# Writing the order of ScalarE and VectorE in the keys' stage anew in an eight-core encoder layer

## The chip, the cores and the metric

The kernel is one launch on all eight cores of one Trainium2 chip. The metric is the device time of the slowest core, in microseconds. Before the change it is 361.45 us, the median of three runs (360.65 to 362.19). No core talks to another: each computes 128 of the 1024 output rows.

## The reference, cut to what matters

One layer of a streaming encoder, batch 1, 1024 tokens, width 1024, in float32. Only the first part bears on the change, and in it the keys and the gates:

```python
proj = rmsnorm(x, norm_mix_g) @ w_in          # split into gq, gk, gv, glr, gg, rq, rk, rv, rg
log_a = log_sigmoid(glr @ gla_w_gate + gla_b_gate) / 16
bcum = cumsum(log_a within a chunk of 64)
contrib = (kc * exp(b_last - bcum))^T @ vc    # state that a chunk hands on, group A
...                                           # group B: fixed decay per head, keys rotated
h = x + mixer(...); h = h + cross_attention(...); h = h + squared_relu_mlp(...)
out = rmsnorm(h, final_norm_g)
```

## The kernel before, in words

**Who computes what.** A core owns one tile of 128 rows and needs the state that all earlier rows leave behind. It therefore computes keys and gates of eight tiles of 128 rows: tile 0 is its own, tiles 1 to 7 are those before it. Everything after that (queries, values, cross-attention, the feed-forward part) is for its own rows alone.

**Precision.** Each product of float32 matrices is made of three TensorE matmuls (`three`, lines 1407 to 1409). An operand is split into a rounded part (`_hi`, made by ScalarE with a copy to fp32r) and the rest (`_lo`, made by VectorE as a difference, in the place of the raw data). TensorE needs both parts of both operands. So each piece of data goes the way DMA, ScalarE, VectorE, TensorE.

**Weights** come in units of 128x2048 floats (1 MB), numbered from 2 to 63. ScalarE's `split_to(end)` (lines 614 to 627) rounds the units up to `end`, VectorE's `lo_to(end)` (1003 to 1014) makes their lower parts. A slot is loaded again when TensorE has used what was in it: SyncE waits for that in `load_unit` (517 to 533).

**The keys' stage**, the place of the change. TensorE takes the tiles one after another (1500 to 1515). For tile n it makes the keys (`keys`, 48 matmuls), and between them small steps for the tile before: `turn_glr(n-1)` (1436, a transpose of 16 gate inputs), `gates(n-1)` (1446, line 1450) and, for tiles 3 and 4, `exponents(n-2)` (1453, lines 1459 and 1463) after two eighths of the keys. From tile 4 on, `own_products(n-2)` follows, 12 matmuls of the own rows with weight unit n-2, and then `exponents(n-1)`. Before a tile, `tile_ready(n)` (1479) waits for both parts of the tile and for buffers.

For each tile ScalarE has to do: `xt_hi_of` (641, round the tile, `xt_hi`), `row_norm` (705, sum of squares of the rows and the reciprocal root, five small instructions behind one wide one), `glr_of` (659, copy the gate inputs), `gate_ln` (648, Abs, Exp, Ln of the gates, `ln_t`), `key_decay` (668, `ee`), `k2_hi_of` (676, the rounded part of the decayed keys, in the trace `k_hi`) and one unit's rounding. VectorE has: `glr_t_of` (1060), `xt_lo_of` (1038), `log_gate` (1043, `la`), `gate_sum` (1052), `decayed_keys` (1080), `split_keys_lo` (498) and one unit's lower part.

The own rows are used twice, first as they are (keys of tile 0) and later scaled with the norm's gains (queries and the like). So they are loaded a second time into `own_x` (line 567), and split again, scaled: `scaled_hi` (714, eight pieces of 128 columns, tile `a_hi`) and `scaled_lo` (1029, eight pieces, `own_x_lo`). `own_products(2)` is the first to need them.

**What sets the order.** Each engine runs its instructions in the order in which they are written, and stands at the first one whose wait has not ended. ScalarE's order in this stage is the loop of lines 728 to 753, VectorE's that of 1113 to 1134, SyncE's (one DMA queue, served in order) that of 561 to 571. There is no scheduler.

Of the kernel before, what the change touches and what calls it, by code (L numbers as in the profile page):

```python
# [16 lines left out]
ALU = mybir.AluOpType  # L17
# [7 lines left out]
P = 128  # L25
D = 1024
SEQ = 1024
KT = D // P
# [113 lines left out]
U_LAG = 2  # L142
# [26 lines left out]
def build(nc, xt_in, xr_in, x_in, mem_in, w_in, wk_in, wg_in, consts_in, rope_in, gains_in, gfin_in, out):  # L169
    with ExitStack() as ctx:  # L170
# [345 lines left out]
        def _(sp):  # L516
# [23 lines left out]
            def load_rows(n):  # L540
                sp.dma_start(xr_raw[:, n - 1, :], xr_in[n - 1, :, :]).then_inc(xr_loaded[n - 1], 16)
# [19 lines left out]
            for n in range(XT_SLOTS + 1, TILES):  # L561
                if n == XT_SLOTS + 1:
                    load_rows(XT_SLOTS)
                load_xt(n)
                if n == XT_SLOTS + 1:
                    sp.wait_ge(k_done, 1)
                    sp.dma_start(own_x[:, :], xt_in[0, :, :]).then_inc(own_reloaded, 16)
                    load_unit(U_Q)
                load_rows(n)
                if XT_SLOTS + 1 < n < TILES:  # L570
                    load_unit(U_Q + n - XT_SLOTS - 1)
# [34 lines left out]
        def _(act):  # L606
# [107 lines left out]
            def scaled_hi():  # L714

                act.wait_ge(own_reloaded, 16)
                act.wait_ge(k_done, 1)
                for kt in range(KT):
                    c = slice(kt * P, (kt + 1) * P)
                    last = copy(a0_hi[:, c], own_x[:, c], gains[:, G_MIX + kt:G_MIX + kt + 1])  # L720
                last.then_inc(scaled_hi_ready, 1)

# [5 lines left out]
            for n in range(TILES):  # L728
                if n == U_Q + 1 + U_LAG + 1:
                    project(0, q_own[:, :])  # L730
                if n >= 1:
                    gate_ln(n - 1)
                if n >= 3:
                    k2_hi_of(n - 2)
                if n == TILES - 2:
                    xf_hi_of(0)
                glr_of(n)
                if n == 0:
                    xt_hi_of(2)

                if n == TILES - 1:
                    project(1, gate[:, 0:512])
                if n >= 2:
                    key_decay(n - 1)
                if n == TILES - 1:
                    xf_hi_of(1)
                if n == 2:
                    scaled_hi()
                split_to(min(n + 1, U_VG))
                if 1 <= n < TILES - 2:  # L750
                    xt_hi_of(n + 2)
                if n + 1 < TILES:
                    row_norm(n + 1)
# [235 lines left out]
        def _(dve):  # L989
# [38 lines left out]

            def scaled_lo():

                dve.wait_ge(scaled_hi_ready, 1)
                for kt in range(KT):
                    c = slice(kt * P, (kt + 1) * P)
                    last = V.scalar_tensor_tensor(a0_lo[:, c], own_x[:, c], gains[:, G_MIX + kt:G_MIX + kt + 1],  # L1034
                                                  a0_hi[:, c].bitcast(F32), ALU.mult, ALU.subtract)
                last.then_inc(scaled_lo_ready, 1)
# [76 lines left out]
            for n in range(TILES):  # L1113
                if n >= 1:
                    glr_t_of(n - 1)
                if 1 <= n <= 3:
                    xt_lo_of(n + 1)
                if n == 1:
                    dve.wait_ge(tables_loaded, 32)
                if n >= 4:  # L1120
                    split_keys_lo(dve, V, n - 3)
                if n == 2 or n >= 4:
                    decayed_keys(n - 2)
                if n >= 1:
                    log_gate(n - 1)
                if n >= 3:
                    gate_sum(n - 1)
                if n == 2:
                    decayed_keys(1)
                if 4 <= n < TILES - 1:  # L1130
                    xt_lo_of(n + 1)
                if n == 3:
                    scaled_lo()
                lo_to(n)
            split_xf_lo(dve, V, 0)
# [827 lines left out]
```

## Time and profile before

| what | value |
|---|---|
| median of three runs | 361.45 us |
| the profiled execution | 361.42 us |
| its span on the slowest core (7) | 359.6 us |
| spans of the eight cores | 355.8 to 359.6 us |
| TensorE busy, core 7 | 339.1 us (94%) |
| VectorE, ScalarE busy | 250.3 us (70%), 232.7 us (65%) |
| bytes read, mean rate | 78.52 MB, 220 GB/s over the span |
| granted TensorE clock, mean | 0.997 of full |

The span goes from the first to the last instruction of a core; what lies around it (1.8 us here) belongs to the time but is not shown. All figures below are from core 7, the slowest. TensorE's busy time counts each matmul from its start to a modelled end, and matmuls overlap, so the distance from one start to the next tells more than a duration. `x8` stands for eight instructions in a row, merged; what stands in brackets is the engine's idle time before the row and what ended it.

### The profile page before, as it was taken

The numbers are of one execution on the slowest core, as the hardware profiler recorded it, in microseconds if no ns is written. First come the engines' busy times: TensorE is split into PE (matmuls) and PEld (weight loads), VectorE is DVE, ScalarE is ACT, GpSimd is POOL, SyncE is SP. The second block draws the span as 40 slices with busy tenths as digits, with TensorE's granted clock in tenths as the row PEclk, the third lists the DMA queues.
The fourth block names the chain that finished last, engine by engine and source line by source line (L and its number), as shares of the span: only waits on it lengthen the run. The fifth ranks groups of instructions, "written<-read, shape, count | busy, mean of one in ns | idle before, by whom it ended". The sixth has DMA issues, their size and how long they took to land.

```text
span 359.6 us, 4835 instructions; the slowest of 8 cores (355.8 to 359.6 us)
## 1 busy us (share of the span) xinstructions
PE 339.1 (94%) x1872; PEld 287.5 (80%) x1872; DVE 250.3 (70%) x294; ACT 232.7 (65%) x336; POOL 9.6 (3%) x11
## 2 busy tenths in 40 slices
PE   0699889999999999999999999999999999999993
PEld 0699778898788888987999888888778888888882
DVE  1534287768578972864769858597797997977743
ACT  3557886676457643525668458476689977987722
POOL 0000000000000004500000000000000000000000
PEclk9999999999999999999999999999999999999998
DMA  7996977334930003055489995993999999999601
GB/s 151 311 315 209 312 269 235 117 104 124 323 151 2 1 0 118 12 223 233 179 256 299 310 347 188 285 358 125 299 310 342 347 334 352 337 301 347 243 1 58
DMA packets 13463, 79.36 MB, mean 221 GB/s; under 512 B 1632, under 2 KB 1792, under 8 KB 5376
## 3 DMA queue, kind: packets, MB, share of 16 engines
q1 hardware_dynamic: 13296, 79.03, 66.8%
q8 instruction: 15, 0.25, 0.2%
q14 instruction: 8, 0.07, 0.1%
q10 hardware_dynamic: 144, 0.02, 0.0%
HBM read 78.52 MB, written 0.52 MB: 220 GB/s over the span
## 4 chain that ended last, share of the span: by engine, by line
PE 90%; ACT 3%; DMA 3%; DVE 1%; issue 1%; SPq 0%; DVEq 0%; ACTq 0%
PE ps L1407 28%; PE ps L1409 27%; PE ps L1408 27%; PE ps L1567 3%; DMA w_raw<-wk_in 3%; PE ps L1450 1%; PE ps L1624 1%; PE ps L1628 1%; PE ps L1459 1%; ACT w_hi L612 1%; ACT a_hi L612 1%; DVE own_x_lo L1034 1%; PE ps L1463 1%; PE ps L1602 1%; PE ps L1615 0%
## 5 line engine op out<-in xcount | busy, mean ns | idle before, releaser
L1014 DVE TENSOR_TENSOR w_raw_lo<-w_raw,w_hi 128x2048 fp32r<-128x2048 f32 x61 | 137.4, 2284 | 14.4 <-ACT w_hi L612 14.4
L612 ACT ACTIVATE w_hi<-w_raw 128x2048 fp32r<-128x2048 f32 x62 | 116.5, 1908 | 9.3 <-DMA w_raw<-w_in 9.2
L1407 PE MATMUL ps<-w_hi,a_hi 128*128 128x512 f32 (+1 forms) x232 | 92.5, 399 | 11.4 <-DVE w_raw_lo L1107 11.1
L1408 PE MATMUL ps<-w_raw_lo,a_hi 128*128 128x512 f32 (+1 forms) x232 | 90.5, 390 | 0.0
L1407 PEld LDWEIGHTS ps<-w_hi,a_hi 128*128 128x128 f32 x232 | 44.6, 192 | 21.8 <-issue 10.3
L1409 PE MATMUL ps<-w_hi,own_x_lo 128*128 128x512 f32 (+2 forms) x136 | 52.9, 389 | 0.0
L1408 PEld LDWEIGHTS ps<-w_raw_lo,a_hi 128*128 128x128 f32 x232 | 44.8, 193 | 8.3
L1409 PE MATMUL ps<-w_hi,a_lo 128*128 128x512 f32 x96 | 37.7, 393 | 0.0
L1407 PE MATMUL ps<-w_hi,xt_hi 128*128 128x272 f32 x112 | 34.6, 309 | 1.6 <-issue 1.6
L1408 PE MATMUL ps<-w_raw_lo,xt_hi 128*128 128x272 f32 x112 | 32.3, 288 | 0.0
L1409 PE MATMUL ps<-w_hi,xt_raw_lo 128*128 128x272 f32 x112 | 32.2, 288 | 0.0
L1409 PEld LDWEIGHTS ps<-w_hi,own_x_lo 128*128 128x128 f32 x136 | 26.7, 196 | 5.4
L1407 PEld LDWEIGHTS ps<-w_hi,xt_hi 128*128 128x128 f32 x112 | 21.7, 194 | 4.2 <-issue 4.1
L1407 PE MATMUL ps<-k_hi,xf_hi 128*128 128x512 f32 x56 | 22.5, 402 | 0.0
L1409 PE MATMUL ps<-k_hi,xr_raw_lo 128*128 128x512 f32 x56 | 21.9, 390 | 0.0
L1408 PE MATMUL ps<-k_lo,xf_hi 128*128 128x512 f32 x56 | 21.9, 390 | 0.0
L1408 PEld LDWEIGHTS ps<-w_raw_lo,xt_hi 128*128 128x128 f32 x112 | 21.7, 194 | 0.1
L1409 PEld LDWEIGHTS ps<-w_hi,xt_raw_lo 128*128 128x128 f32 x112 | 21.6, 193 | 0.0
L1409 PEld LDWEIGHTS ps<-w_hi,a_lo 128*128 128x128 f32 x96 | 18.0, 188 | 4.2
L612 ACT ACTIVATE a_hi<-ps 128x512 fp32r<-128x512 f32 x14 | 8.3, 594 | 19.8 <-PE ps L1567 19.8
L1407 PE MATMUL ps<-mem_hi,w_hi 128*128 128x256 f32 x64 | 18.5, 288 | 0.0
L1409 PE MATMUL ps<-mem_hi,w_raw_lo 128*128 128x256 f32 x64 | 18.0, 281 | 0.0
(210 smaller groups left out, 534.8 us busy)
## 6 DMA issues: line engine op xcount, KB each, us to landing
w_raw<-w_in SPq DMA_DIRECT2D x62, 1024.0 KB, 11.8
xt_raw<-xt_in SPq DMA_DIRECT2D x7, 512.0 KB, 7.2
xr_raw<-xr_in SPq DMA_DIRECT2D x7, 512.0 KB, 10.6
w_raw<-wk_in SPq DMA_DIRECT2D x3, 528.0 KB, 12.2
mem_raw<-mem_in SPq DMA_DIRECT2D x1, 1024.0 KB, 5.1
w_raw<-wk_in SPq DMA_DIRECT2D x2, 264.0 KB, 6.7
own_x<-xt_in SPq DMA_DIRECT2D x2, 256.0 KB, 5.4
h<-x_in SPq DMA_DIRECT2D x1, 512.0 KB, 11.5
```

The costliest lines, as they stand in the source:

```text
L612: return A.activation(dst, src, ACT.Copy, scale=scale)
L1014: V.tensor_tensor(lo_of(u), raw_of(u), hi_of(u).bitcast(F32), ALU.subtract).then_inc(w_lo_ready, 1)
L1034: last = V.scalar_tensor_tensor(a0_lo[:, c], own_x[:, c], gains[:, G_MIX + kt:G_MIX + kt + 1], a0_hi[:, c].bitcast(F32), ALU.mult, ALU.sub ...
L1407: T.matmul(dst, a_hi, b_hi, start=start, stop=False)
L1408: T.matmul(dst, a_hi, b_lo, start=False, stop=False)
L1409: return T.matmul(dst, a_lo, b_hi, start=False, stop=stop)
L1450: T.matmul(ps[:, GATE_BANK, 0:GK_COLS], glr_t[0:GATE_ROWS, n % 2, :], wg[0:GATE_ROWS, :], start=True, stop=True).then_inc(z_done, 1)
L1459: last = T.matmul(dst, mixer_table(C_SUF, P), la_of(n), start=True, stop=n == 1)
L1463: last = T.matmul(dst, ones[:, :], la_sum[:, (n - 1) % 2, :], start=False, stop=True)
L1567: last = T.transpose(ps[:, bank, (col + b) * P:(col + b + 1) * P], src[:, b * P:(b + 1) * P], ident)
L1602: last = T.matmul(ps[:, bank, b * 2 * DV:(b + 1) * 2 * DV], src[0:CHUNK, b * P:(b + 1) * P], v_own[0:CHUNK, c:c + 2 * DV], start=True, sto ...
L1624: T.matmul(ps[:, bank, c], at[:, g * HEADS + hd, :], v_own[:, g * 512 + hd * DV:g * 512 + (hd + 1) * DV], start=True, stop=False, skip_gro ...
```

## The change

ScalarE's loop over the tiles is written anew. The rounding of a tile (`xt_hi_of`) stands ahead of a weight unit's rounding, ahead of `row_norm` and, for tile 4, ahead of `key_decay(1)`; a weight unit's rounding (`split_to`) comes last in a pass, behind `row_norm` and, from the pass of tile 2 on, behind `gate_ln`, which moves from the next pass's beginning into this one; the own queries' copy (`project(0)`) comes one pass earlier, and the first piece of rows for the turned keys (`xf_hi_of(0)`) stands behind `key_decay(5)` and no longer ahead of `glr_of(6)`. The own rows' scaled rounding (`scaled_hi`) leaves ScalarE: VectorE makes it, eight `tensor_scalar` between `xt_lo_of(4)` and `log_gate(2)`. VectorE's other pieces keep their order but for two: from tile 5 on `xt_lo_of` stands ahead of `log_gate`, and the first piece of rows for the turned keys (`split_xf_lo(0)`) stands ahead of unit 6's lower part. SyncE issues the second load of the own rows as soon as tile 0's keys are done, ahead of the load of tile 4.

```diff
--- before.py
+++ after.py
@@ -561,10 +561,10 @@
             for n in range(XT_SLOTS + 1, TILES):
                 if n == XT_SLOTS + 1:
                     load_rows(XT_SLOTS)
+                    sp.wait_ge(k_done, 1)
+                    sp.dma_start(own_x[:, :], xt_in[0, :, :]).then_inc(own_reloaded, 16)
                 load_xt(n)
                 if n == XT_SLOTS + 1:
-                    sp.wait_ge(k_done, 1)
-                    sp.dma_start(own_x[:, :], xt_in[0, :, :]).then_inc(own_reloaded, 16)
                     load_unit(U_Q)
@@ -711,46 +711,46 @@
-            def scaled_hi():
-
-                act.wait_ge(own_reloaded, 16)
-                act.wait_ge(k_done, 1)
-                for kt in range(KT):
-                    c = slice(kt * P, (kt + 1) * P)
-                    last = copy(a0_hi[:, c], own_x[:, c], gains[:, G_MIX + kt:G_MIX + kt + 1])
-                last.then_inc(scaled_hi_ready, 1)
-
...
-            for n in range(TILES):
-                if n == U_Q + 1 + U_LAG + 1:
-                    project(0, q_own[:, :])
-                if n >= 1:
-                    gate_ln(n - 1)
-                if n >= 3:
-                    k2_hi_of(n - 2)
-                if n == TILES - 2:
-                    xf_hi_of(0)
+            for n in range(2):
+                if n:
+                    gate_ln(0)
                 glr_of(n)
                 if n == 0:
                     xt_hi_of(2)
-
+                if n == 1:
+                    xt_hi_of(3)
+                row_norm(n + 1)
+            gate_ln(1)
+            glr_of(2)
+            xt_hi_of(4)
+            key_decay(1)
+            row_norm(3)
+            gate_ln(2)
+            split_to(3)
+            for n in range(3, TILES):
+                k2_hi_of(n - 2)
+                glr_of(n)
+                if n == U_Q + U_LAG + 1:
+                    project(0, q_own[:, :])
                 if n == TILES - 1:
                     project(1, gate[:, 0:512])
-                if n >= 2:
-                    key_decay(n - 1)
+                key_decay(n - 1)
+                if n == TILES - 2:
+                    xf_hi_of(0)
+                if n < TILES - 2:
+                    xt_hi_of(n + 2)
+                if n < TILES - 1:
+                    row_norm(n + 1)
                 if n == TILES - 1:
                     xf_hi_of(1)
-                if n == 2:
-                    scaled_hi()
+                if n < TILES - 1:
+                    gate_ln(n)
                 split_to(min(n + 1, U_VG))
-                if 1 <= n < TILES - 2:
-                    xt_hi_of(n + 2)
-                if n + 1 < TILES:
-                    row_norm(n + 1)
@@ -1026,6 +1026,15 @@
+            def scaled_hi():
+
+                dve.wait_ge(own_reloaded, 16)
+                dve.wait_ge(k_done, 1)
+                for kt in range(KT):
+                    c = slice(kt * P, (kt + 1) * P)
+                    last = V.tensor_scalar(a0_hi[:, c], own_x[:, c], gains[:, G_MIX + kt:G_MIX + kt + 1], None, ALU.mult)
+                last.then_inc(scaled_hi_ready, 1)
+
@@ -1110,29 +1119,36 @@
...
+            glr_t_of(2)
+            xt_lo_of(4)
+            scaled_hi()
+            log_gate(2)
+            gate_sum(2)
+            scaled_lo()
+            lo_to(3)
+            for n in range(4, TILES):
+                glr_t_of(n - 1)
+                split_keys_lo(dve, V, n - 3)
+                decayed_keys(n - 2)
+                if n < TILES - 1:
                     xt_lo_of(n + 1)
-                if n == 3:
-                    scaled_lo()
+                log_gate(n - 1)
+                gate_sum(n - 1)
+                if n == TILES - 1:
+                    split_xf_lo(dve, V, 0)
                 lo_to(n)
-            split_xf_lo(dve, V, 0)
```

How the instructions of ScalarE stand from the gate inputs of tile 2 on (`glr`), before:

```order
L612 ACTIVATE glr<-ps,rstd 128x16
L673 ACTIVATE ee<-ps 128x256
L612 ACTIVATE a_hi<-own_x,gains 128x128 x8
L612 ACTIVATE w_hi<-w_raw 128x2048
L612 ACTIVATE xt_hi<-xt_raw 128x1024
L708 ACTIVATE gate,stat<-xr_raw 128x1024
```

and from the same row on with the change:

```order
L612 ACTIVATE glr<-ps,rstd 128x16
L612 ACTIVATE xt_hi<-xt_raw 128x1024
L673 ACTIVATE ee<-ps 128x256
L708 ACTIVATE gate,stat<-xr_raw 128x1024
L630 ACTIVATE rstd<-stat,consts 128x1
L631 ACTIVATE rstd<-rstd 128x1
L711 ACTIVATE kdr<-rstd 128x1
L612 ACTIVATE kdr<-consts,kdr 128x4
L655 ACTIVATE ln_t<-ps 128x256
L656 ACTIVATE ln_t<-ln_t 128x256
L657 ACTIVATE ln_t<-ln_t 128x256
L612 ACTIVATE w_hi<-w_raw 128x2048
```

Tile 4's rounding (`xt_hi`) is now second and not fifth, the eight scaled roundings (`a_hi`) are gone, and unit 2's rounding (`w_hi`) is last.

VectorE from the turned gate inputs of tile 2 (`glr_t`) to those of tile 3, before:

```order
L1065 COPY glr_t<-ps 32x128
L1041 TENSOR_TENSOR xt_raw_lo<-xt_raw,xt_hi 128x1024
L1049 SCALAR_TENSOR_TENSOR la<-ps,ln_t 128x256
L1058 TENSOR_TENSOR la_sum<-la_sum,la 128x256
L1034 SCALAR_TENSOR_TENSOR own_x_lo<-own_x,gains,a_hi 128x128 x8
L1014 TENSOR_TENSOR w_raw_lo<-w_raw,w_hi 128x2048
L1065 COPY glr_t<-ps 32x128
```

and with the change:

```order
L1074 COPY glr_t<-ps 32x128
L1050 TENSOR_TENSOR xt_raw_lo<-xt_raw,xt_hi 128x1024
L1035 TENSOR_SCALAR a_hi<-own_x,gains 128x128 x8
L1058 SCALAR_TENSOR_TENSOR la<-ps,ln_t 128x256
L1067 TENSOR_TENSOR la_sum<-la_sum,la 128x256
L1043 SCALAR_TENSOR_TENSOR own_x_lo<-own_x,gains,a_hi 128x128 x8
L1014 TENSOR_TENSOR w_raw_lo<-w_raw,w_hi 128x2048
L1074 COPY glr_t<-ps 32x128
```

The eight scaled roundings are put in between tile 4's lower part and `la`; nothing else moves here.

## Rows read from the trace of the kernel before

**Rows 1.** What TensorE waited for, longest first (us in total, times, longest).

```profile
PE ps L1407 <- DVE w_raw_lo L1107: 11.1, 3, 8.4
```

**Rows 2.** TensorE in order of time, around tile 4 (start us, us, instruction).

```profile
39.72 0.69 PE L1450 MATMUL ps<-wg,glr_t 32*128 32x256 f32 x2
...
41.79 0.28 PE L1409 MATMUL ps<-w_hi,xt_raw_lo 128*128 128x256 f32 x1
43.64 0.36 PE L1407 MATMUL ps<-w_hi,xt_hi 128*128 128x272 f32 x1 [1.56 <-issue]
...
45.05 0.28 PE L1409 MATMUL ps<-w_hi,xt_raw_lo 128*128 128x256 f32 x1
46.13 0.70 PE L1459 MATMUL ps<-la,tables 128*128 128x256 f32 x2 [0.80 <-DVE la L1049]
...
49.99 0.28 PE L1409 MATMUL ps<-w_hi,xt_raw_lo 128*128 128x256 f32 x1
51.08 0.69 PE L1450 MATMUL ps<-wg,glr_t 32*128 32x256 f32 x2 [0.82 <-DVE glr_t L1065]
```

**Rows 3.** TensorE, the same place one tile later.

```profile
60.54 0.28 PE L1409 MATMUL ps<-w_hi,xt_raw_lo 128*128 128x256 f32 x1
60.75 0.69 PE L1450 MATMUL ps<-wg,glr_t 32*128 32x256 f32 x2
```

**Rows 4.** ScalarE in order of time, the passes of tiles 2 and 3.

```profile
36.81 0.39 ACT L673 ACTIVATE ee<-ps 128x256 f32<-128x256 f32 x1 [1.61 <-PE ps L1459]
37.09 2.44 ACT L612 ACTIVATE a_hi<-own_x,gains 128x128 fp32r<-128x128 f32 x8
...
41.24 1.04 ACT L612 ACTIVATE xt_hi<-xt_raw 128x1024 fp32r<-128x1024 f32 x1
42.18 1.04 ACT L708 ACTIVATE gate<-xr_raw 128x1024 f32<-128x1024 f32 x1
...
44.35 0.37 ACT L655 ACTIVATE ln_t<-ps 128x256 f32<-128x256 f32 x1
...
45.20 0.42 ACT L657 ACTIVATE ln_t<-ln_t 128x256 f32<-128x256 f32 x1
```

**Rows 5.** VectorE in order of time: tile 4's lower part to `glr_t`, and a later `tensor_scalar`.

```profile
42.31 1.23 DVE L1041 TENSOR_TENSOR xt_raw_lo<-xt_raw,xt_hi 128x1024 fp32r<-128x1024 f32 x1 [3.65 <-ACT xt_hi L612]
45.65 0.42 DVE L1049 SCALAR_TENSOR_TENSOR la<-ps,ln_t 128x256 f32<-128x256 f32 x1 [2.12 <-ACT ln_t L657]
...
46.45 2.19 DVE L1034 SCALAR_TENSOR_TENSOR own_x_lo<-own_x,gains,a_hi 128x128 fp32r<-128x128 f32 x8
48.56 2.28 DVE L1014 TENSOR_TENSOR w_raw_lo<-w_raw,w_hi 128x2048 fp32r<-128x2048 f32 x1
50.76 0.27 DVE L1065 COPY glr_t<-ps 32x128 f32<-32x128 f32 x1
...
175.94 0.48 DVE L1237 TENSOR_SCALAR diag<-consts,stat 128x128 f32<-128x128 f32 x2
```

**Rows 6.** SyncE's issue of the second load of the own rows (start us, us).

```profile
28.52 0.56 SPq L567 DMA_DIRECT2D own_x<-xt_in  x1
```

**Rows 7.** The same load among the DMA issues: size, us from issue to landing.

```profile
own_x<-xt_in SPq DMA_DIRECT2D x1, 512.0 KB, 6.6
```

**Rows 8.** TensorE at the end of the stage: gates of tile 6, first product of unit 6.

```profile
81.55 0.69 PE L1450 MATMUL ps<-wg,glr_t 32*128 32x256 f32 x2
...
89.51 0.39 PE L1407 MATMUL ps<-w_hi,a_hi 128*128 128x512 f32 x1
```

**Rows 9.** What SyncE's weight loads waited for (us in total, times, longest).

```profile
SPq L533 <- PE ps L1409: 189.6, 39, 14.2
```

**Rows 10.** Feed-forward part: stretch; TensorE, its loads, VectorE, ScalarE, GpSimd; clock, DMA, GB/s.

```profile
260.00:300.00 40.00, 39.80 (x180) 31.93 (x179) 36.67 (x28) 35.83 (x35) 0.00 (x0) 1.00 1.00 334
```

**Rows 11.** In order of time near the end: unit 62's rounding, unit 61's first product.

```profile
335.69 1.92 ACT L612 ACTIVATE w_hi<-w_raw 128x2048 fp32r<-128x2048 f32 x1 [0.54 <-DMA w_raw<-w_in]
...
345.22 0.48 PE L1407 MATMUL ps<-w_hi,a_hi 128*128 128x512 f32 x1
```

More of the change, by code:

```diff
@@ L1112, in _ @@
             dve.wait_ge(consts_loaded, 16)
-            for n in range(TILES):
+            for n in range(3):
                 if n >= 1:
                     glr_t_of(n - 1)
-                if 1 <= n <= 3:
                     xt_lo_of(n + 1)
@@ L1119, in _ @@
                     dve.wait_ge(tables_loaded, 32)
[L1120 to L1123, printed above, removed]
+                if n == 2:
+                    decayed_keys(0)
                 if n >= 1:
                     log_gate(n - 1)
-                if n >= 3:
-                    gate_sum(n - 1)
                 if n == 2:
                     decayed_keys(1)
-                if 4 <= n < TILES - 1:
+            glr_t_of(2)
[10 more added lines that the diff above has]
+                if n < TILES - 1:
                     xt_lo_of(n + 1)
-                if n == 3:
-                    scaled_lo()
+                log_gate(n - 1)
+                gate_sum(n - 1)
+                if n == TILES - 1:
+                    split_xf_lo(dve, V, 0)
                 lo_to(n)
-            split_xf_lo(dve, V, 0)
             split_keys_lo(dve, V, TILES - 3)
```

## The prediction

> **What bounds the kernel now.** I read the page's engine lines first, then TensorE's waits, then its instructions in order of time around the longest waits, then ScalarE and VectorE in the same stretch, then the DMA issues, and at last the end of the kernel, where the weights come in fastest.
>
> TensorE is busy for 339.1 of 359.6 us, so a gain can only come from the 20.5 us in which it stands, or from the tail. 11.1 us of them lie at the very start, where it waits for the first key weights [rows 1]; the change touches nothing there, since ScalarE's order differs only after `glr_of(2)`. The next three are all within ten microseconds, in tile 4 [rows 2]: 1.56 us before the first product of the tile, 0.80 us before `exponents(2)`, 0.82 us before `gates(3)`. After these the waits view has no entry for TensorE at all. So the three gaps are what the change can win.
>
> How long is each really? The idle time in brackets is counted from a modelled end, so I take distances from start to start. Between 43.64 and 45.05 eleven steps of the keys take 1.41 us, 0.13 us each [rows 2]. Gap one is 43.64 less 41.79, 1.85, less 0.13: 1.72 us. Gap two is 46.13 less 45.05, 1.08, less 0.13: 0.95 us. Gap three is 51.08 less 49.99, 1.09, less the 0.21 us that the same step takes one tile later without a wait [rows 3]: 0.88 us. Together **3.55 us**.
>
> Why do they stand there? Gap one is called "issue", but it ends with VectorE's lower part of tile 4, which starts at 42.31, takes 1.23 us and had itself stood idle for 3.65 us until ScalarE had rounded tile 4 (41.24, 1.04 us) [rows 4, 5]. ScalarE had that rounding behind eight scaled roundings of the own rows (2.44 us from 37.09) and behind a weight unit's. Gap two waits for `la`, made at 45.65, right after ScalarE's logarithm at 45.20 [rows 4, 5]: ScalarE was late there too, by the same work. Gap three waits for `glr_t`, which stood on VectorE behind `la`, the scaled lower parts and unit 2's lower part, without a pause from 45.65 to 50.76 [rows 5]. One delay on ScalarE, handed on three times.
>
> **The change, part by part.** I place the new order on the old durations.
>
> Tile 4's rounding. ScalarE was idle for 1.61 us before 36.81, so it is free from 35.20 [rows 4]. The rounding goes in there if tile 4 has landed. The second load of the own rows now goes ahead of tile 4 on the one queue, so tile 4 can at worst land where the second of the two landed before: 28.52 plus 6.6 is 35.1 [rows 6, 7]. So the rounding runs from 35.20 to 36.24, and `ee` keeps its place at 36.81: cost nothing, covered by the idle time. VectorE is free from 42.31 less 3.65, 38.66, and then has the tile's lower part done at 39.89. TensorE wants it at 41.79 plus 0.13, 41.92: 2.0 us in hand. Gap one goes.
>
> The scaled roundings on VectorE. The trace has no `tensor_scalar` of this kind in this place. The nearest row is the pair of 128x128 `tensor_scalar` at 175.94: 0.48 us for both. Merged rows hold the tail of their last instruction: the eight two-source pieces of 46.45 take 2.19 us but only 2.11 to the next start, a tail of 0.08. Less that, the pair gives 0.20 us from one start to the next [rows 5]. The lower bound is that; the upper one is ScalarE's own, 2.44 us for eight, 0.31 each [rows 4]; between them lie the two-source pieces, 0.26 each. I take 0.20, since it is the same instruction and size on the same engine: eight from 39.89 end at 41.5. By the upper bound they end at 42.3.
>
> `la`. `gates(2)` ends at 39.72 plus 0.69, 40.41 [rows 2]. ScalarE has by then finished `row_norm(3)`, which takes 44.35 less 42.18, 2.17 us, and now follows `ee` at 37.09, so it ends at 39.26. The three gate functions take 45.20 plus 0.42 less 44.35, 1.27 us [rows 4], from 40.45 to 41.72. `la` runs from 41.77 to 42.19. TensorE comes to `exponents(2)` at 41.92 plus 1.41 plus 0.13, 43.46: 1.3 us in hand. Gap two goes, and by the upper bound of the roundings it goes too (42.3 plus 0.42 is 42.7).
>
> `glr_t`. From `la` to the scaled lower parts 0.80 us, these 2.11 us, unit 2's lower part 2.20 us, all from start to start [rows 5]: 41.77, 42.57, 44.68, 46.88, and `glr_t` is done at 47.15. Unit 2's rounding, behind the gate functions, takes 1.92 us [rows 11] and is done at 43.6, before VectorE comes to it. TensorE comes to `gates(3)` at 43.46 plus 3.86 (46.13 to 49.99) plus 0.21 [rows 2, 3], 47.53. That is **0.3 us in hand**, the thinnest place of the change. By the upper bound of the roundings `glr_t` is ready at 47.7 and 0.2 us of gap three stay.
>
> What is late next? The weight units are now rounded behind `row_norm` and the gate functions. The latest is unit 6. Its `gates(6)` moves from 81.55 to 78.00 and ends at 78.69 [rows 8]; the gate functions end at 80.0, the rounding at 81.9. VectorE has `la` and its sum done at 80.85, then a piece of rows for the turned keys, at most as long as a tile's 1.23 us, then unit 6's lower part, 2.28 us: 84.4. TensorE wants it at 89.51 less 3.55, 85.96 [rows 8]: 1.6 us in hand. The three engines do the same work as before but for eight instructions, and no DMA is added; so the rest of the stage costs nothing.
>
> Does the rest of the kernel keep the 3.55 us? 39 of SyncE's weight loads wait for a TensorE instruction, 189.6 us in sum [rows 9]: the loads are released by TensorE's progress and move up with it, and so does what waits for them. Nothing downstream hangs on a fixed time.
>
> **The sum.** 361.42 for the profiled execution less 3.55 is **357.9 us**. That execution lies 0.03 us from the median of the three runs, so I set it against 361.45 without a correction: a ratio of 0.990.
>
> **The rivals.**
>
> A: a piece of a gap stays (358.3 to 359.4). The thin place is `glr_t`; the eight roundings have from 39.89 to 41.77, 0.235 us each, and every 0.1 us above that puts 0.8 us on VectorE's chain, of which 0.3 is free. Or tile 4 lands later than 35.1, since its load now has another ahead of it: its rounding would end at 36.24 without that, 0.57 us ahead of `ee`, and beyond these `ee` is late, which TensorE waits for. For it: 0.3 us is little. Against it: the nearest row gives 0.20. A stall of 0.4 to 1.5 us remains; 359.0 at its middle.
>
> B: the weights pace the end and the gain is given back (359.7 to 361.4). For it: between 260 and 300 us the DMA engines are full, at 334 GB/s [rows 10], 3.14 us for a unit of 1.049 MB, and ScalarE waits 0.54 us for unit 62 [rows 11]. Against it: TensorE is busy for 39.80 of these 40 us, so it isn't waiting, and it has much in hand at the end. Unit 62 has landed at 335.69; 1.92 and 2.28 us later both parts are there, at 339.9. TensorE begins unit 61 at 345.22 [rows 11] and unit 62 twelve products after it. Even if the whole stream stood still, TensorE 3.55 us earlier would still find it. If it did pace the end, the time would be 361.4. The page HBM Reference of the Trainium skill (section Specifications (TRN2)) has two cores share a domain of memory with some 358 GB/s for each, by which a unit takes at least 2.93 us, an estimate from that figure; the row's 334 GB/s agrees with it. By that rule alone a full stream can't be hurried, and the kernel would stay at 361.4.
>
> C: slower. The scaled rounding writes fp32r, which the pair at 175.94 doesn't; were it much dearer on VectorE, it would stand ahead of `la`. The gain is used up when eight pieces exceed 0.235 each by 0.3 plus 3.55 us, at 0.72 us each; at 1.0 each the time is 361.42 less 3.55 plus 6.12 less 0.33, 363.7 us. Against it: three times any row of that size, ScalarE's included.
>
> **How the numbers follow.** The forecast, all three gaps gone, has 0.78. A has 0.12, B 0.07, C 0.03. A measurement of this kernel can tell about 0.5% from no change, 1.8 us, so faster means below 359.6. That is the forecast and nearly all of A: 0.89. Within 0.5%: B and the rest of A, 0.08. Slower: C, 0.03. The range: the forecast's own spread is some 0.6 us to either side, since three runs of before lie between 360.65 and 362.19; upwards it takes in A to 359.4. So 357.2 to 359.4, and B and C are left out.
>
> **What would show it.** In the profile after: no idle time of TensorE over 0.2 us between 40 and 55 us; `gates(3)` at about 47.5 and no wait for `la`; tile 4's rounding ahead of `ee` at about 35.2; eight `tensor_scalar` of 0.20 us each from 39.9; `ee` still near 36.8; `gates(4)` at about 57.2 where it was at 60.75 [rows 3]; unit 6's lower part done before 86; the span near 356.1. The forecast is wrong if TensorE waits for `glr_t` or `xt_raw_lo` in tile 4, if a wait of over 0.5 us shows anywhere later, or if the distance from tile 5 to the end of the span has grown.

## The result

| | before | with the change |
|---|---|---|
| median of 4 and 4 runs | 361.36 us (360.65 to 362.19) | 357.31 us (355.92 to 357.60) |
| ratio, 95% interval | | 0.988 (0.9846 to 0.9913) |
| profiled execution: time, span of its slowest core | 361.42 us, 359.6 us (core 7) | 357.60 us, 355.7 us (core 6) |
| TensorE, VectorE, ScalarE busy | 339.1, 250.3, 232.7 us | 338.0, 253.2, 230.7 us |

The change is faster, by more than this kernel's measurement needs. The forecast, 357.9 us, is a ratio of 0.990 and lies in the interval. But the ratio's middle, 0.988, is 357.1 us on the basis of 361.45 and lies just under the low end of my range, 357.2: the gain is larger than the range allowed.

First the waits view of TensorE in the profile after (us in total, times, longest):

```profile
PE ps L1423 <- DVE w_raw_lo L1116: 11.3, 2, 8.5
```

This answers to [rows 1] and is the only entry. The three that stood beside it before, `issue` 1.6, `glr_t` 0.8 and `la` 0.8, are gone. Next, TensorE in order of time (start us, us, instruction), where L1466 are the gates, L1475 the exponents, L1423 to L1425 the products:

```profile
39.40 0.69 PE L1466 MATMUL ps<-wg,glr_t 32*128 32x256 f32 x2
...
41.59 0.28 PE L1423 MATMUL ps<-w_hi,xt_hi 128*128 128x272 f32 x1
...
42.92 0.28 PE L1425 MATMUL ps<-w_hi,xt_raw_lo 128*128 128x256 f32 x1
43.05 0.60 PE L1475 MATMUL ps<-la,tables 128*128 128x256 f32 x2
...
47.01 0.69 PE L1466 MATMUL ps<-wg,glr_t 32*128 32x256 f32 x2
```
```profile
56.68 0.69 PE L1466 MATMUL ps<-wg,glr_t 32*128 32x256 f32 x2
```

From `gates(2)` to `gates(3)` it is 7.61 us; before it was 11.36 (51.08 less 39.72 [rows 2]). The difference, 3.75, is the same to 0.02 us on every core but core 3, whose clock fell before, and 0.20 more than the three gaps, 3.55. Of that, 0.18 can be read: TensorE's first steps behind a wait take longer. The twelve products that start at 41.59 take 1.33 us to the start of the twelfth, and took 1.41 behind gap one; the pair of exponents takes 0.60 us, and took 0.70 behind gap two [rows 2]. What ended the gaps is seen on ScalarE:

```profile
34.60 0.27 ACT L612 ACTIVATE glr<-ps,rstd 128x16 f32<-128x16 f32 x1 [0.38 <-PE ps L1425]
34.78 1.05 ACT L612 ACTIVATE xt_hi<-xt_raw 128x1024 fp32r<-128x1024 f32 x1
36.49 0.39 ACT L673 ACTIVATE ee<-ps 128x256 f32<-128x256 f32 x1 [0.66 <-PE ps L1475]
36.77 1.05 ACT L708 ACTIVATE gate<-xr_raw 128x1024 f32<-128x1024 f32 x1
...
40.13 0.39 ACT L655 ACTIVATE ln_t<-ps 128x256 f32<-128x256 f32 x1 [1.09 <-PE ps L1466]
...
41.32 1.90 ACT L612 ACTIVATE w_hi<-w_raw 128x2048 fp32r<-128x2048 f32 x1
```

and on VectorE:

```profile
38.27 1.20 DVE L1050 TENSOR_TENSOR xt_raw_lo<-xt_raw,xt_hi 128x1024 fp32r<-128x1024 f32 x1
39.40 1.64 DVE L1035 TENSOR_SCALAR a_hi<-own_x,gains 128x128 fp32r<-128x128 f32 x8
41.45 0.42 DVE L1058 SCALAR_TENSOR_TENSOR la<-ps,ln_t 128x256 f32<-128x256 f32 x1 [0.41 <-ACT ln_t L657]
...
42.25 2.18 DVE L1043 SCALAR_TENSOR_TENSOR own_x_lo<-own_x,gains,a_hi 128x128 fp32r<-128x128 f32 x8
44.35 2.28 DVE L1014 TENSOR_TENSOR w_raw_lo<-w_raw,w_hi 128x2048 fp32r<-128x2048 f32 x1
46.55 0.27 DVE L1074 COPY glr_t<-ps 32x128 f32<-32x128 f32 x1
...
81.34 2.29 DVE L1014 TENSOR_TENSOR w_raw_lo<-w_raw,w_hi 128x2048 fp32r<-128x2048 f32 x1
```

Tile 4's rounding fills the time in which ScalarE had stood idle before `ee`: of 1.61 us [rows 4], 0.66 are left. The eight scaled roundings take 1.64 us on VectorE where ScalarE took 2.44. `la` starts 0.03 us behind ScalarE's last gate function, and ScalarE itself now waits for `gates(2)` (1.09 us), not the other way round.

**A measure that leaves out the start.** The kernel's first 35 us hold a wait for the first key weights, and what they last differs from core to core and from run to run. In the trace of before, on its slowest core, ScalarE's copy of tile 2's gate inputs starts here:

```profile
34.93 0.27 ACT L612 ACTIVATE glr<-ps,rstd 128x16 f32<-128x16 f32 x1 [0.38 <-PE ps L1409]
```

Over the eight cores of that execution it starts at 31.6 to 34.9 us, over those of the profile after at 32.6 to 34.6. No instruction's order differs before it on the engines; only the queue issues the own rows earlier. So I take for each core the time from this copy to the end of its span, called "the rest" in the expectations. Before it is 324.17 to 325.04 us, median **324.70**; with the change 320.97 to 321.27, median **321.11**: 3.59 us less. The cores differ by a few tenths in it, where whole spans differ by 2 to 4 us.

Most of these tenths lie behind TensorE's last matmul, where the last small steps and the store of the output take 6.3 to 7.0 us, with or without the change. Up to the start of that matmul the rest is steadier. On the slowest cores, before and after:

```profile
353.32 0.40 PE L1409 MATMUL ps<-w_hi,a_lo 128*128 128x512 f32 x1
```
```profile
349.25 0.40 PE L1425 MATMUL ps<-w_hi,a_lo 128*128 128x512 f32 x1
```

From the copy that is 318.39 and 314.65 us. Over the cores it is 318.34 to 318.40 before (317.89 on core 0), median 318.38, and 314.57 to 314.66 with the change, median 314.64: **3.74 us** less. This is the size of the effect; 3.59 is the same with the tail's scatter in it.

Gaps of TensorE are given below from start to start, less what the same step takes without a wait: 0.12 or 0.13 us for a product or for the exponents of tile 4, 0.21 for the gates, 0.23 for the exponents of tile 5.

### The profile page after: what moved, and what is told of

It reads as the page before. It is cut to its first block, busy times and chain, and to the rows that moved or that the text cites. A ratio compares the mean times of both kernels' runs of the same rounds, so it can differ in the third digit from the quotient of the medians.

```text
span 355.7 us, 4835 instructions; the slowest of 8 cores (353.6 to 355.7 us)
## 1 busy us (share of the span) xinstructions
PE 338.0 (95%) x1872; PEld 287.1 (81%) x1872; DVE 253.2 (71%) x302; ACT 230.7 (65%) x328; POOL 9.6 (3%) x11
## 4 chain that ended last, share of the span: by engine, by line
PE 95%; DMA 3%; ACT 1%; DVE 0%; SPq 0%; issue 0%; DVEq 0%; ACTq 0%
PE ps L1423 29%; PE ps L1425 28%; PE ps L1424 28%; PE ps L1583 3%; DMA w_raw<-wk_in 3%; PE ps L1466 1%; PE ps L1640 1%; PE ps L1475 1%; PE ps L1644 1%; PE ps L1479 1%; PE ps L1618 1%; PE ps L1631 0%; PE ps L1459 0%; SPq L546 0%; DVE w_raw_lo L1116 0%
## 5 line engine op out<-in xcount | busy, mean ns | idle before, releaser
L1423 PE MATMUL ps<-w_hi,a_hi 128*128 128x512 f32 (+1 forms) x232 | 92.3, 398 | 11.6 <-DVE w_raw_lo L1116 11.3
L1423 PEld LDWEIGHTS ps<-w_hi,a_hi 128*128 128x128 f32 x232 | 44.6, 192 | 21.8 <-issue 10.4
L1425 PE MATMUL ps<-w_hi,own_x_lo 128*128 128x512 f32 (+2 forms) x136 | 52.9, 389 | 0.0
L1425 PE MATMUL ps<-w_hi,a_lo 128*128 128x512 f32 x96 | 37.7, 393 | 0.0
L1423 PE MATMUL ps<-w_hi,xt_hi 128*128 128x272 f32 x112 | 34.4, 308 | 0.0
L1425 PE MATMUL ps<-w_hi,xt_raw_lo 128*128 128x272 f32 x112 | 32.2, 288 | 0.0
L1425 PEld LDWEIGHTS ps<-w_hi,own_x_lo 128*128 128x128 f32 x136 | 26.7, 196 | 5.3
L1423 PEld LDWEIGHTS ps<-w_hi,xt_hi 128*128 128x128 f32 x112 | 21.7, 194 | 2.5 <-issue 2.3
L1423 PE MATMUL ps<-k_hi,xf_hi 128*128 128x512 f32 x56 | 22.5, 402 | 0.0
L1425 PE MATMUL ps<-k_hi,xr_raw_lo 128*128 128x512 f32 x56 | 21.9, 390 | 0.0
L1425 PEld LDWEIGHTS ps<-w_hi,xt_raw_lo 128*128 128x128 f32 x112 | 21.5, 192 | 0.0
L1425 PEld LDWEIGHTS ps<-w_hi,a_lo 128*128 128x128 f32 x96 | 18.0, 188 | 4.2
L1423 PE MATMUL ps<-mem_hi,w_hi 128*128 128x256 f32 x64 | 18.5, 288 | 0.0
L1425 PE MATMUL ps<-mem_hi,w_raw_lo 128*128 128x256 f32 x64 | 18.0, 281 | 0.0
```

The lines of the kernel that those rows point to most:

```text
L1423: T.matmul(dst, a_hi, b_hi, start=start, stop=False)
L1425: return T.matmul(dst, a_lo, b_hi, start=False, stop=stop)
```

## The experiments

Theory: the gain is the three gaps, one delay of ScalarE's handed on. It needs tile 4's rounding early, the scaled roundings off ScalarE, and the gate functions ahead of the weight unit. Rivals: the queue's new order does it; one of the moves does all of it; VectorE pays for what ScalarE is spared.

**The comparison again**, the changed kernel without an edit, in five rounds.

> The changed kernel once more, in five rounds. My theory: the change takes exactly the three gaps of tile 4, 3.6 us, out of the part behind the copy of tile 2's gate inputs on ScalarE (from there to the end 324.7 us before, 321.1 after, median of the eight cores), and the rest of the 4.05 us between the medians is chance in the first 34 us, where each core waits for its first key weights. Then this run gives a ratio of 0.990 (0.988 to 0.992), about 357.8, and again 321.1 us behind that copy. Rival: something in the change shortens the beginning as well; then the ratio stays near 0.988 and the copy of tile 2's gate inputs comes earlier, by some 0.5 us at the slowest core, than in the profiles of before.

Measured: 356.94 us (356.56 to 357.83, 4 runs) against 360.59 (360.43 to 362.12, 7 runs), ratio 0.9886 (0.9859 to 0.9913), and the rest is 320.99. The medians are 3.65 us apart, where those of the first comparison were 4.05; the middles of the ratios are 4.1 and 4.3 us on the basis of 361.45. The rival, a shorter beginning, does not show: on the slowest core the copy of the gate inputs starts at 35.06 us here, at 34.93 in the profile before. The mean span over all eight cores is 357.84 us in the 7 runs and 354.15 in the 4, 3.7 us apart, like the 3.74.

So 3.7 us is what a core gains; the comparisons' middles are somewhat above it. One source of more is on record for the slowest core. In three of the ten executions of the kernel before whose cores are listed, one core has a mean granted clock of 0.987 where the others have 0.993 to 0.999, and it is each time the slowest, by 0.1, 0.7 and 1.7 us. In the eight executions with the change no core is below 0.994. A core whose clock falls behind a pause makes the kernel before slower still (last section). How much of the 0.4 to 0.6 us this is, and how much is chance, is open.

**Only the queue's part.** The kernel before, with the second load of the own rows ahead of tile 4's.

```diff
                     load_rows(XT_SLOTS)
-                load_xt(n)
-                if n == XT_SLOTS + 1:
                     sp.wait_ge(k_done, 1)
                     sp.dma_start(own_x[:, :], xt_in[0, :, :]).then_inc(own_reloaded, 16)
+                load_xt(n)
```

> The kernel before with SyncE's new order alone: the second load of the own rows ahead of tile 4's. My theory: this load was never waited for, so 324.7 us remain behind the copy of tile 2's gate inputs and all three gaps of tile 4 (1.7, 0.95, 0.9 us). Rival (the load of unit 2 lands earlier and helps): up to 0.5 us less.

Measured: the rest 324.83 (324.67 to 325.41), all three gaps as before. Alone it is worth nothing.

**The reverse**: the whole change, but the queue as it was before.

> The whole change but for its part in the queue: the second load of the own rows stays behind tile 4's load, as before. Tells whether the engines' new order needs it. My theory: it doesn't. Tile 4's rounding then reads a tile that has landed a little earlier, and the scaled roundings, which VectorE comes to only at about 39, read own rows that land about 35: no wait of TensorE, the rest (per core, from ScalarE's copy of tile 2's gate inputs to the span's end) 321.1 us, as with the whole change. Rival: the own rows land late behind the tile's half megabyte and VectorE waits for them, with la behind: a wait for the load on VectorE before the scaled roundings and the rest 321.5 or more.

Measured: the rest 321.11, no gap on any core. The engines' new order doesn't need the queue's, and the rival falls.

**Only tile 4's rounding ahead of ScalarE's scaled roundings.**

```diff
                 if n == 2:
+                    xt_hi_of(4)
                     scaled_hi()
                 split_to(min(n + 1, U_VG))
-                if 1 <= n < TILES - 2:
+                if 1 <= n < TILES - 2 and n != 2:
                     xt_hi_of(n + 2)
```

> The kernel before with one call moved: tile 4 rounded ahead of the scaled roundings, which stay on ScalarE. My theory: the three gaps are one delay of ScalarE, handed on. Gap one goes, but the gate functions are as late as before, so gap two grows by what gap one was, to 2.5 to 2.6 us, and gap three stays at 0.9: 324.7 us behind the copy, no gain at all. Rival (each gap is its own delay): gap one goes and the others stay, 323.0 us.

Measured: 361.89 us for its one run, the rest 325.38 (324.80 to 326.84). Gap one goes, and gap two grows to 2.75 to 2.78 us: TensorE comes to `la` earlier, and `la` comes no earlier. On core 2 nothing more happened, and the rest is 324.80: no gain, as expected. What I had not expected is that on the seven others TensorE's granted clock fell to half near the end of that pause (from 0.7 us before it to 1.1 us behind it) and the rest is above 324.7. Windows of core 0 (stretch, its length; PE, PEld, DVE, ACT, POOL busy; granted clock, DMA share, GB/s):

```profile
42.00:43.00 1.00, 0.31 (x3) 0.10 (x1) 0.00 (x0) 0.87 (x6) 0.00 (x0) 1.00 1.09 328
43.00:44.00 1.00, 0.00 (x0) 0.00 (x0) 0.00 (x0) 0.94 (x4) 0.00 (x0) 1.00 0.90 246
44.00:45.00 1.00, 0.09 (x1) 0.09 (x1) 0.54 (x2) 1.00 (x3) 0.00 (x0) 0.82 0.92 315
45.00:46.00 1.00, 1.00 (x3) 0.82 (x4) 1.00 (x4) 0.08 (x1) 0.00 (x0) 0.50 0.97 344
46.00:47.00 1.00, 1.00 (x4) 0.82 (x3) 1.00 (x5) 0.00 (x0) 0.00 (x0) 0.50 1.12 340
```

and what TensorE waited for on that core, where gap one has gone into gap two, and gap three is hidden because TensorE is slow on its way to it:

```profile
PE ps L1460 <- DVE la L1050: 2.6, 1, 2.6
```

**Only the scaled roundings to VectorE**, ahead of `log_gate(2)`; ScalarE else as before.

```diff
-                if n == 2:
-                    scaled_hi()
                 split_to(min(n + 1, U_VG))
...
                     decayed_keys(n - 2)
+                if n == 3:
+                    scaled_hi()
```

> The kernel before with the scaled roundings on VectorE, ScalarE's order else as it was (unit 2's rounding still ahead of tile 4's). My theory: ScalarE is relieved of 2.4 us but then stands at unit 2's landing, and tile 4 behind it: between 0.6 and 1.8 us are won, by how early unit 2 lands on a core, and gap three stays at 0.9 us. 322.9 to 324.1 us behind the copy. Rival (the scaled roundings were the whole delay): 2.4 us or more are won, 322.3 or less.

Measured: 360.32 us for its one run, the rest 323.92 (322.37 to 324.50); core 0 has no gap one, but 0.55 and 0.89 us for gaps two and three and a new one of 0.64 before tile 5's products resume; core 7 has 1.31, 0.95 and 0.88. It gives 0.8 us, and not the same on each core.

**Both of these moves**, the weight unit still ahead of row_norm and the gate functions.

```diff
                 if n == 2:
-                    scaled_hi()
+                    xt_hi_of(4)
                 split_to(min(n + 1, U_VG))
-                if 1 <= n < TILES - 2:
+                if 1 <= n < TILES - 2 and n != 2:
                     xt_hi_of(n + 2)
...
+                if n == 3:
+                    scaled_hi()
```

> The kernel before with two edits: the scaled roundings on VectorE, and tile 4's rounding ahead of weight unit 2's; row_norm and the gate functions stay behind the unit, in every pass. Alone, the first left the rest at 323.9 and the second at 325.4 (before 324.7). Tells whether the two together are enough. My theory: they aren't, since row_norm(3) and the gate functions wait behind unit 2, and unit 2's rounding for its landing, which differs from core to core: gap one gone on all cores, before exponents(2) 0.2 to 1.0 us left, before gates(3) about 1.0, the rest 322.9 to 323.3. Rival 1: both together free enough of ScalarE and all gaps go, the rest 321.1 to 321.5. Rival 2: the weight unit lands so late that more is lost than the estimate says, as with only pass 2 changed, where ScalarE stood up to 3.1 us before unit 4 and the rest was 324.5: over 323.8.

Measured: the rest 323.75 (322.37 to 324.22), above what I expected and just short of rival 2. Gap one is gone everywhere; before `exponents(2)` 0.42 to 1.67 us stay, before `gates(3)` 0.85 to 0.90, and on five cores 0.3 to 0.8 come new in tile 5. Core 3 shows why the cores differ, on ScalarE:

```profile
37.24 1.92 ACT L612 ACTIVATE w_hi<-w_raw 128x2048 fp32r<-128x2048 f32 x1 [1.12 <-DMA w_raw<-w_in]
39.06 1.04 ACT L708 ACTIVATE gate<-xr_raw 128x1024 f32<-128x1024 f32 x1
```

Free earlier, ScalarE comes to the weight unit before that has landed, and everything behind it waits for the load.

**Only the pass of tile 2 in the new order**; the later passes keep the old one.

```diff
-                if n >= 1:
+                if n >= 1 and n != 3:
                     gate_ln(n - 1)
...
+                if n == 2:
+                    xt_hi_of(4)
...
-                    scaled_hi()
+                    row_norm(3)
+                    gate_ln(2)
                 split_to(min(n + 1, U_VG))
...
```

(At their old places tile 4's rounding and `row_norm(3)` are left out; VectorE's scaled roundings as in the run above.)

> The kernel before, with the new order in the pass of tile 2 alone (tile 4's rounding ahead, row_norm and the gate functions ahead of the weight unit, scaled roundings on VectorE); from tile 3 on both engines keep the old order, where the weight unit stands ahead of the tile's rounding and of row_norm. Tells whether the rewriting of the later passes matters. My theory: it does, since the old order puts unit 4's rounding of 1.9 us ahead of the next tile's: the three gaps go from tile 4, but la of the next tile comes 0.9 to 1.3 us late and tile 5's lower part about 0.9 us late on most cores; the rest 322.5 to 323.3. Rival: the later passes' order is of no account, since they had no wait before: the rest 321.1, as with the whole change.

Measured: 361.16 us for its one run, the rest 324.50 (322.96 to 325.86). By the median that is as good as nothing gained: worse than I expected, the mechanism right and its size wrong. The three gaps are gone from tile 4, but in tile 5 TensorE waits 1.1 to 2.5 us for `la` and 0.75 for the tile's lower part. Core 0, ScalarE, and last VectorE's `la`:

```profile
46.00 1.92 ACT L612 ACTIVATE w_hi<-w_raw 128x2048 fp32r<-128x2048 f32 x1 [3.11 <-DMA w_raw<-w_in]
...
47.82 1.04 ACT L612 ACTIVATE xt_hi<-xt_raw 128x1024 fp32r<-128x1024 f32 x1
48.76 1.04 ACT L708 ACTIVATE gate<-xr_raw 128x1024 f32<-128x1024 f32 x1
...
52.22 0.42 DVE L1052 SCALAR_TENSOR_TENSOR la<-ps,ln_t 128x256 f32<-128x256 f32 x1 [4.36 <-ACT ln_t L657]
```

I had counted the unit's rounding, 1.9 us, and not ScalarE's wait for its landing, 1.92 to 3.25 us over the cores. In the changed kernel the next unit is rounded behind tile 5's rounding and the gate functions, at 48.93, and without a wait. So the rewriting of the later passes, which looked needless in a profile without waits there, keeps the gain. On cores 0, 2, 4 and 6, where the pause was 2.3 to 2.5 us, the granted clock then fell to half for some 3.4 us, and the rest is 325.35 to 325.86, nothing gained; on the other four, with the clock at full, it is 322.96 to 323.66, 1.9 to 2.6 us above the whole change. Which part of the later rewriting matters (ScalarE's, or VectorE's with `xt_lo_of` ahead of `log_gate`) wasn't tried.

**The scaled roundings back on ScalarE**, in the new order, between `key_decay(1)` and `row_norm(3)`.

```diff
             key_decay(1)
+            scaled_hi()
             row_norm(3)
             gate_ln(2)
...
```

> The whole change but for one part: the scaled roundings stay on ScalarE, there placed between key_decay(1) and row_norm(3), behind ee. Tells what the move to VectorE is worth once the order is new. My theory: ScalarE has 2.44 us more before gates' functions: it reaches them at about 41.8 instead of 40.45, la is ready at 43.5, about when TensorE wants it, and VectorE's three pieces behind it end at 48.5, so glr_t is late by some 0.9 us. One gap of 0.8 to 1.1 us before gates(3), the rest about 322.0 (321.8 to 322.6). Rival: the order on ScalarE alone does all of it, and the move to VectorE is worth nothing: the rest 321.1. Rival 2: both gaps two and three return in full, the rest 323 or more.

Measured: 358.11 us for its one run, the rest 321.94 (321.88 to 322.17), one gap of 0.86 to 0.89 us before `gates(3)`. As expected. To TensorE's last matmul it is 315.60 us: the order is worth 2.78 us of the 3.74, VectorE's part on top of it 0.96.

**The scaled roundings made twice, three and four times** on VectorE, the whole change else.

```diff
+                made = 0
...
-                for kt in range(KT):
+                for kt in 2 * [*range(KT)]:
...
+                    made += 1
+                    if kt == KT - 1 and made < 2 * KT:
+                        chain.done(last)
```

> The kernel with the whole change, but VectorE makes the eight scaled roundings of the own rows twice in a row (sixteen instructions, one wait for completion between; the result is the same). Measured per core from ScalarE's copy of tile 2's gate inputs to the span's end: 324.7 us before the change, 321.1 with it. My theory: a piece costs 0.20 us on VectorE, the second eight 1.6 us and some 0.1 for the wait; la is late by little or nothing (it had 1.3 us in hand), and glr_t, which had 0.3 in hand, makes TensorE wait some 0.9 to 1.2 us before gates(3). So one gap of about 1.0 us comes back, none at exponents(2) over 0.3, and the rest is about 322.0 (321.8 to 322.5). Rival 1: VectorE's chain had far more in hand than 0.3 us: no gap, the rest 321.1. Rival 2: the pieces are dear because of what they write: each over 0.3, a gap over 2 us and two places of waiting, the rest over 323.

> The whole change with the eight scaled roundings made three times. Twice gave one gap of 0.97 us before gates(3) and the rest 322.2; four times gave 3.46 us before exponents(2) and 0.97 before gates(3), the rest 325.4 on four cores, and on the other four about 1.8 more, since the granted clock fell to half in that pause for some 5 us. My theory: each further round costs 1.7 us, so the pause before exponents(2) is 3.46 less 1.7, about 1.75 us, with 0.97 before gates(3): the rest 323.8 (323.6 to 324.1), and the clock stays at full on all cores, as it did behind the pause of 1.72 us of the kernel before on seven cores of eight. Rival: what lowers the clock isn't the pause but VectorE's long row of instructions or the loads at that moment; then cores at half clock show again, with the rest over 325 on them.

> The same with the eight roundings made four times: 24 pieces more, some 5.0 us on VectorE ahead of la. My theory: la comes about 3 to 3.7 us after TensorE wants it, and glr_t some 1.0 us after TensorE wants it then, two pauses with about 4.2 us in sum; the rest about 325.2, so a change with roundings of 0.8 us each would have been no faster than before (the price from which the slower case of my prediction decides). What happened when only tile 4 was moved (a pause of 2.8 us in one place, then 3.4 us at half of TensorE's clock on seven cores of eight) may come again: then up to 1.7 us more, the rest up to 327. Rival: the clock fell there for another reason than the long pause (the tile's other work, the transfers at that moment); then it stays at full here, on all cores. A second rival: much of VectorE's delay is absorbed by the loads and units later on, the rest under 324.

Measured, the rest: twice 322.16 (321.97 to 322.39), a gap of 0.86 to 0.90 us before `gates(3)` and one of 0.09 before `exponents(2)`; three times 323.79, gaps of 1.77 and 0.88 on every core; four times 3.46 before `exponents(2)`, and 0.89 before `gates(3)` on cores 0, 3, 5 and 6, whose rest is 324.94 to 325.42. To TensorE's last matmul it is 314.64 for once, then 315.70, 317.40 and (on those cores) 319.05. The steps are 1.06, 1.70 and 1.65: after the first, which uses up what was in hand, every eight pieces cost their own time, 1.70 us with the wait between two rounds. Core 6 with twice as many, VectorE and then TensorE:

```profile
38.75 3.34 DVE L1036 TENSOR_SCALAR a_hi<-own_x,gains 128x128 fp32r<-128x128 f32 x16
42.00 0.41 DVE L1062 SCALAR_TENSOR_TENSOR la<-ps,ln_t 128x256 f32<-128x256 f32 x1
...
47.10 0.27 DVE L1078 COPY glr_t<-ps 32x128 f32<-32x128 f32 x1
```
```profile
47.42 0.48 PE L1470 MATMUL ps<-wg,glr_t 32*128 32x256 f32 x1 [0.82 <-DVE glr_t L1078]
```

From the first scaled rounding to `la` it is 3.25 us where it was 2.05, 1.20 more, since 0.41 of it had been VectorE's wait for the logarithm. Counted from this core's copy of the gate inputs, at 33.95 (34.60 in the profile after), `glr_t` starts 1.20 us later, at 13.15 for 11.95, but `gates(3)` only 1.06 or 1.07 later: VectorE's chain to `glr_t` had some **0.13 us in hand**. The profile after agrees: `glr_t` ends at 46.82, TensorE starts on it 0.05 us later where it waits for it, and `gates(3)` stands at 47.01. That is the margin of the whole change, measured.

With four times as many the clock fell to half during the pause on the other four cores, for 6.8 us on cores 1, 2 and 7, whose rest is 327.1 to 327.2, and for 3.4 us on core 4, with 325.92. Core 1, windows as above:

```profile
43.00:44.00 1.00, 0.00 (x0) 0.00 (x0) 0.96 (x5) 0.00 (x0) 0.00 (x0) 1.00 0.86 238
44.00:45.00 1.00, 0.00 (x0) 0.00 (x0) 1.00 (x6) 0.00 (x0) 0.00 (x0) 0.53 0.99 328
45.00:46.00 1.00, 0.74 (x2) 0.65 (x3) 0.97 (x4) 0.00 (x0) 0.00 (x0) 0.50 1.06 336
```

## What the prediction had right, and which steps failed

The measured ratio, 357.1 us on the prediction's basis, lies outside the range on the side of a larger gain, if only by 0.1 us. The mechanism is what the runs show; two sizes were wrong, and they stand behind the list.

The profiled execution after has its copy of the gate inputs 0.33 us earlier than the one I worked from (34.60, 34.93). With 0.33 added to its times:

| step | predicted | measured |
|---|---|---|
| tile 4's rounding starts | 35.20 | 35.11 |
| `ee` keeps its place | 36.81 | 36.82 |
| scaled roundings start, start to start each | 39.89, 0.20 | 39.73, 0.195 |
| `la` starts | 41.77 | 41.78 |
| `exponents(2)` | 43.46 | 43.38 |
| `gates(3)` | 47.53 | 47.34 |
| `glr_t` in hand | 0.3 | 0.13 |
| unit 6's lower part done | 84.4 | 84.0 |
| `gates(4)` | 57.2 | 57.0 |
| gain, to TensorE's last matmul | 3.55 | 3.74 |

(0.195 is the row's 1.64 us for eight less the tail of 0.08, over eight.)

- **The three gaps are one delay.** Shown: with one cause taken away alone the time moves into the next gap (only tile 4), with all of them the three go together.
- **The scaled rounding on VectorE costs 0.20 us.** Shown, also for what it writes, fp32r, which the row I took it from does not. Rival C's mechanism exists, its price doesn't. Its break-even, 0.72 us a piece, amounts to 4.2 us more on VectorE. Four times the work added 5.1 (three rounds of 1.70), and the rest was then 325.4, 0.7 above before; so some 4.4 us more, or 0.74 a piece, would have used up the gain, an estimate close to the prediction's.
- **Rival A** did not happen, but it was the right place to look: 0.13 us of margin. That the gap did not come back owes something to luck, since the sum had promised 0.3.
- **Rival B** fell. To TensorE's last matmul all that the gaps gave is there (3.75 at `gates(3)`, 3.74 at the end), so nothing was given back where the stream is full. Its sentence on the Trainium skill's page HBM Reference (section Specifications (TRN2)) went by some 358 GB/s for each core. The trace after has 333 to 345 GB/s in its slices from about 260 to 325 us, so a rate near that is there, but what it limits isn't the end of the chain.
- **The queue's part** I counted as a risk to tile 4's landing, "at worst" at 35.1. In the profile after tile 4 lands at 31.6 to 34.2 us over the cores and its rounding starts as planned; on core 3 just so, landed at 34.10 and started at 34.12. With the old order of the queue the time is the same.
- **The later passes.** I wrote that the rest of the stage costs nothing, which is so for the change as it is. I did not say that the gain depends on them, and only the run with the new order in one pass showed it: 1.9 to 2.6 us are lost without them on four cores, and all of it on the four whose clock fell.

**The term that was too small: "Together 3.55 us".** It counts the three waits and nothing behind them. The runs show 3.74. The difference is that a wait also makes TensorE's next steps longer, by 0.08 us behind gap one and 0.10 behind gap two. Both stood in the rows: 1.41 us for the products behind gap one, 0.70 for the pair of exponents. I took them for what these steps always take, and so I also had TensorE come to `exponents(2)` 0.08 and to `gates(3)` 0.19 us too late, which is where the promised margin of `glr_t` went. With 3.74 in the sum the forecast is 357.7.

**The spread that was too narrow: "the forecast's own spread is some 0.6 us to either side, since three runs of before lie between 360.65 and 362.19".** A comparison of four runs with four has an interval of 0.0033 to either side, 1.2 us; I gave it 0.7 downwards. With the sum alone put right the low end would be 357.0, with both steps 356.5, and 357.1 is inside. The other comparison's middle, 0.9886 or 357.3 us, lies in my range and this one's does not: which side of the edge a middle of 0.988 falls on was chance. The first 34 us of the slowest core, which wait for the first loads, are where spans scatter most; that they make up the scatter of the untraced runs, with the clock of single cores and the tail, is argued, not shown.

## What to carry over

When several short waits of the bounding engine follow one another, look for one late engine behind them, and count them together: an edit that ends only the first makes the next longer. Count with each wait what the steps right behind it take longer than the same steps without one. On an engine that works its list in order, put what another engine waits for ahead of what waits for a load; an order that is harmless while the engine is late becomes a wait for the load once it is early, so the passes behind the repaired one must be reordered too. Compare such edits from a point behind the scatter of the start to TensorE's last matmul, core by core, which tells 0.1 us in one profile where a time of the whole needs several runs; but take the range of a forecast from the interval of the comparison.

## What the runs showed of the hardware

A single pause of TensorE can cost more than itself. Behind a wait of 1.7 us its first product took 0.20 us to the next start and not 0.12, and behind one of 0.95 us its first pair of exponents 0.70 us and not 0.60, at full clock.

And the granted clock can fall from full (2.4 GHz) to half (1.2 GHz). It did so in or behind pauses of 2.75 us on seven cores of eight, for 3.4 us (6.8 on one); 2.3 to 2.5 us on four of four (only the pass of tile 2, with a second pause of 0.75 us close behind); 3.46 us on four of eight, for 6.8 us on three and 3.4 on one. In the profile before it fell on core 3 alone, whose gap one was 2.20 us, where the other seven had 1.72. It stayed at full on all eight cores at a pause of 1.77 us, and on the four cores of only the pass of tile 2 with 1.1 to 1.9 us.

What it costs depends on what follows. With the roundings made four times 6.8 us at half clock cost about 1.8 us (327.2 against 325.4), gap three being hidden in them. With only tile 4 moved, 3.4 us at half clock cost 0.4 to 0.7 us to the last matmul (318.90 to 319.17 against core 2's 318.52). On core 3 of the profile before they cost nothing: the other two gaps vanished in them, and its distance to the last matmul is 318.34 like that of the others. Why the clock falls on some cores and not on others in the same pause is open. At half clock a later gap can vanish, since TensorE arrives late at it, so a count of waits alone misleads: read the granted clock beside it.

The start of the keys' stage differed between the cores of one execution by 1.6 to 3.6 us, by kernel (31.6 to 34.9 us at the same instruction in the profile before). What decides which core is late wasn't tried.
